# Reordering the tail of the three-branch mixer: where the last attention head, the branch norms and the first output products stand on each engine

## What was changed

The hunks do this:

- PE: head 7 becomes an ordinary call of `head`, with the convolution's variance sum ahead of its transposes. The first output product no longer stands between its turns and its last mixes. `out_pair(1, 0)` comes ahead of `out_pair(0, 1)`, and the weight blocks are laid out to match.
- ACT: it scales all four probability tiles of head 7 (before: two, and DVE the other two). The Hyena squares move from inside head 6 to behind that. The squares of the centred convolution move from DVE to ACT. The root of the convolution's variance comes ahead of the last two copies, and the rounding of output tiles 0 and 1 behind them. The attention root comes ahead of the rounding of tiles 2 and 3.
- DVE: it only centres the convolution, each tile waited for; `mixed(7)` is issued ahead of the wait for the SiLU.
- The sums change banks, and the semaphore counts follow.

```diff
@@ -871,16 +871,16 @@
                                      start=True, stop=True)
 
             def conv_mean():
-                after(ln_in, 2)
-                ones_sum(HYENA_BANKS[1], [conv_acc[:, i, :] for i in range(CT)]).then_inc(ln_sum, 1)
+                after(ln_in, 1)
+                ones_sum(HYENA_BANKS[0], [conv_acc[:, i, :] for i in range(CT)]).then_inc(ln_sum, 1)
 
             def conv_variance():
                 after(ln_squared, 2)
-                ones_sum(HYENA_BANKS[1], conv_squares).then_inc(ln_sum, 1)
+                ones_sum(HYENA_BANKS[0], conv_squares).then_inc(ln_sum, 1)
 
             def hyena_sum():
                 after(norm_squared, 3 + 4)
-                ones_sum(HYENA_BANKS[0], hyena_squares).then_inc(norm_sum, 1)
+                ones_sum(HYENA_BANKS[1], hyena_squares).then_inc(norm_sum, 1)
 
             def out_pair(half, pair):
 
@@ -941,29 +941,23 @@
                 head(5, lambda: run_idle(1, freed=mixed_copied, by=5), first_inverse)
                 head(6, lambda: inverse(1, 1), conv_mean)
                 hyena_sum()
-                turn(7, 0)
-                turn(7, 1)
-                conv_variance()
-                mix(7, 0)
-                mix(7, 1)
-                turn(7, 2)
-                turn(7, 3)
+                head(7, conv_variance, nothing)
+
                 after(probs_ready, 32)
                 after(norm_split, 3 + 2)
+                after(norm_rms, 2)
                 out_pair(0, 0)
                 after(norm_squared, 3 + 7)
-                ones_sum(HYENA_BANKS[1], conv_squares).then_inc(norm_sum, 1)
-                mix(7, 2)
-                mix(7, 3)
-                after(turned_copied, 32)
+                ones_sum(TURN_BANKS[0], conv_squares).then_inc(norm_sum, 1)
+                after(norm_squared, 3 + 5)
                 ones_sum(TURN_BANKS[1], mla_squares, 0, 3)
                 after(norm_squared, 3 + 8)
                 ones_sum(TURN_BANKS[1], mla_squares, 3, 4).then_inc(norm_sum, 1)
-                after(norm_split, 3 + 4)
-                out_pair(0, 1)
                 after(mixed_copied, 8)
                 after(norm_rms, 4)
                 out_pair(1, 0)
+                after(norm_split, 3 + 4)
+                out_pair(0, 1)
                 out_pair(1, 1)
                 after(norm_split, 3 + 8)
                 for half in range(2):
@@ -1456,9 +1450,9 @@
                                          bias=row_shift[:, t:t + 1], accum_out=row_sum[:, t:t + 1]
                                          ).then_inc(probs_ready, 1)
 
-                def over_sums(h, tiles=TT):
+                def over_sums(h):
                     act.wait_ge(row_ready, c.next(row_ready))
-                    for t in range(tiles):
+                    for t in range(TT):
                         nc.scalar.activation(probs[:, h % 2, t, :], probs[:, h % 2, t, :], ACT.Copy,
                                              scale=row_inv[:, t:t + 1]).then_inc(probs_scaled, 1)
 
@@ -1534,23 +1528,24 @@
                 over_sums(5)
                 head(5)
                 over_sums(6)
-                def square_hyena():
-                    act.wait_ge(norm_in, c.next(norm_in))
-                    for i in range(CT):
-                        nc.scalar.activation(hyena_squares[i], y[:, 2 + i, :], ACT.Square).then_inc(norm_squared, 1)
-
-                head(6, square_hyena)
-                over_sums(7, 2)
-                root(HYENA_BANKS[0], CW, mix_rms)
+                head(6)
+                over_sums(7)
+                act.wait_ge(norm_in, c.next(norm_in))
+                for i in range(CT):
+                    nc.scalar.activation(hyena_squares[i], y[:, 2 + i, :], ACT.Square).then_inc(norm_squared, 1)
+                for i in range(CT):
+                    act.wait_ge(ln_centered, c.next(ln_centered))
+                    nc.scalar.activation(conv_squares[i], conv_acc[:, i, :], ACT.Square).then_inc(ln_squared, 1)
+                mla_square(2)
+                root(HYENA_BANKS[1], CW, mix_rms)
                 turned(7, 0)
                 turned(7, 1)
-                mla_square(2)
-                round_off([y_hi[k] for k in (0, 1)])
                 act.wait_ge(ln_sum, c.next(ln_sum, 2))
-                inverse_root(late_rms[:], bank[HYENA_BANKS[1]][:], 1.0 / CW).then_inc(norm_rms, 1)
-                silu_and_sine()
+                inverse_root(late_rms[:], bank[HYENA_BANKS[0]][:], 1.0 / CW).then_inc(norm_rms, 1)
                 turned(7, 2)
                 turned(7, 3)
+                round_off([y_hi[k] for k in (0, 1)])
+                silu_and_sine()
                 for i in range(CT):
                     act.wait_ge(norm_scaled, c.next(norm_scaled))
                     nc.scalar.activation(y[:, i, :], scaled[:, i, :], ACT.Silu,
@@ -1559,11 +1554,11 @@
                     act.wait_ge(ln_out, c.next(ln_out))
                     nc.scalar.activation(conv_squares[i], y[:, i, :], ACT.Square).then_inc(norm_squared, 1)
                 exp_and_log()
-                root(HYENA_BANKS[1], CW, mix_rms)
                 mla_square(3)
                 c.add(mixed_copied, 8)
+                root(TURN_BANKS[0], CW, mix_rms)
+                root(TURN_BANKS[1], T, late_rms)
                 round_off([y_hi[k] for k in (2, 3)])
-                root(TURN_BANKS[1], T, late_rms)
                 round_off([y_hi[k] for k in (4, 5, 6, 7)])
                 for m in range(DC):
                     prepare(m, stage + 1)
@@ -2151,7 +2146,6 @@
                 def hyena_done():
                     y_update(1, 1)
                     dve.sem_inc(norm_in, 1)
-                    dve.sem_inc(ln_in, 1)
 
                 def first_terms():
                     fold(0, 1)
@@ -2170,29 +2164,20 @@
                     y_update(1, 0)
                     dve.sem_inc(ln_in, 1)
 
-                def last_sums_and_centre():
-                    dve.wait_ge(row_ready, c.at(row_ready))
-                    for t in range(2, TT):
-                        nc.vector.tensor_scalar(probs[:, 1, t, :], probs[:, 1, t, :], row_inv[:, t:t + 1], None,
-                                                ALU.mult).then_inc(probs_scaled, c.add(probs_scaled))
+                def centre():
                     dve.wait_ge(ln_sum, c.next(ln_sum, 2) - 1)
                     for i in range(CT):
-                        nc.vector.scalar_tensor_tensor(conv_acc[:, i, :], bank[HYENA_BANKS[1]][:], -1.0 / CW,
-                                                       conv_acc[:, i, :], ALU.mult, ALU.add
-                                                       ).then_inc(ln_centered, c.add(ln_centered))
-                    for i in range(CT):
-                        dve.wait_ge(ln_centered, c.at(ln_centered) + i - 1)
-                        nc.vector.tensor_tensor(conv_squares[i], conv_acc[:, i, :], conv_acc[:, i, :], ALU.mult
-                                                ).then_inc(ln_squared, c.add(ln_squared))
-
-                head(6, branches_done, hyena_done, last_sums_and_centre)
+                        link(nc.vector.scalar_tensor_tensor(conv_acc[:, i, :], bank[HYENA_BANKS[0]][:], -1.0 / CW,
+                                                            conv_acc[:, i, :], ALU.mult, ALU.add), ln_centered)
+
+                head(6, branches_done, hyena_done, centre)
                 factor_ready()
                 scale_tiles([y[:, 2 + i, :] for i in range(CT)], OUT_NORM + 2, mix_rms)
                 remainders((0, 1))
                 factor_ready()
                 scale_tiles([conv_acc[:, i, :] for i in range(CT)], LN_G, late_rms)
+                mixed(7)
                 dve.wait_ge(ln_out, c.next(ln_out, 2))
-                mixed(7)
                 factor_ready()
                 scale_tiles([y[:, i, :] for i in range(CT)], OUT_NORM, mix_rms)
                 remainders((2, 3))
@@ -2628,7 +2613,7 @@
         out.append(block_of(rope(4 * g) + nope(4 * g) + [keys[:, :P], keys[:, P:]] + rope(4 * g + 2)))
         out.append(block_of(nope(4 * g + 2) + [values[:, :P], values[:, P:]]))
     out_half = down_blocks(np.concatenate([w_out[768:], w_out[512:768], w_out[:512]]))
-    return out + [out_half[n] for n in (0, 1, 4, 5, 2, 3, 6, 7)]
+    return out + [out_half[n] for n in (0, 4, 1, 5, 2, 3, 6, 7)]
 
 
 def layer_columns(i):
```

More of the change, by code:

```diff
@@ L86 @@
     "pe": {"taps_summed": 2, "x_updated": 24, "pair_free": 44, "w_split": 158, "x_split": 24, "x_summed": 24, "hidden_split": 44, "tile_free":
-           14, "ln_in": 2, "ln_squared": 2, "layer_loaded": 96, "filt_sine": 4, "spec_free": 4, "even_ready": 8, "signal_ready": 2, "signal_timed": 4, "out_spec_ready": 4,
+           14, "ln_in": 1, "ln_squared": 2, "layer_loaded": 96, "filt_sine": 4, "spec_free": 4, "even_ready": 8, "signal_ready": 2, "signal_timed": 4, "out_spec_ready": 4,
            "norm_summed": 2, "norm_split": 11, "norm_rms": 4, "q_copied": 8, "q_roped": 8, "k_copied": 8,
@@ L92 @@
```

(6 more changed lines are left out.)

## The program it belongs to

```python
def mla_mixer(h_q, h_kv, k_pe, positions, q_norm, w_qb, kv_norm, w_kvb):
    ...
        s = jnp.einsum('bqhd,bkhd->bhqk', qb, k).astype(jnp.float32)
        p = jax.nn.softmax(s, axis=-1).astype(v.dtype)
        return jnp.einsum('bhqk,bkhd->bqhd', p, v)      # 8 heads, 512 channels

def conformer_conv_mixer(h_conv, dw_w, dw_b, ln_g, ln_b):
    a, g = jnp.split(h_conv, 2, axis=-1)
    u = a * jax.nn.sigmoid(g)
    u = depthwise_conv(u, dw_w, dw_b)
    return jax.nn.silu(layernorm(u, ln_g, ln_b))        # 256 channels
```

## Baseline

| | |
|---|---|
| time, median of 3 runs | 3309.3 us (3305.63 to 3311.47) |
| profiled execution | 3305.63 us, span 3303.8 us |
| TensorE matmul busy | 3199.9 us, 97% of the span |
| VectorE, ScalarE, GpSimd busy | 49%, 20%, 61% |
| chain that ended last | PE 84%, DVE 8%, issue 3%, POOL 3%, ACT 1% |
| granted TensorE clock, mean | 0.995 |

### Profiler output for the unedited kernel

How to read it: one execution, slowest core, us unless ns; L and a number is a source line. 1 busy time by engine, 2 the same in 40 slices (tenths; PEclk the granted TensorE clock), 3 DMA queues, 4 the chain that set the end, 5 groups by cost and what they waited for, 6 DMA issues and landing times.

```text
span 3303.8 us, 44432 instructions
## 1 busy us (share of the span) xinstructions
PE 3199.9 (97%) x14486; PEld 2553.0 (77%) x14486; DVE 1627.3 (49%) x1953; ACT 666.8 (20%) x1207; POOL 2001.0 (61%) x1548
## 2 busy tenths in 40 slices
PE   8999998899999999999899999999999999999998
PEld 6788875578887788886568888788777777778886
DVE  6662267643312656138753331565667775543312
ACT  2110126521101111014541100211132232121100
POOL 6566671266666656674156666756566666766665
PEclk9999999999999999999999999999999999999999
DMA  4223320033233222331022233322222222232232
GB/s 156 83 83 96 115 83 26 20 95 96 95 96 123 91 77 90 99 109 54 14 64 95 95 95 96 117 71 70 80 71 77 71 77 71 90 96 95 95 96 82
DMA packets 77434, 281.28 MB, mean 85 GB/s; under 512 B 9383, under 2 KB 9767, under 8 KB 76777
## 3 DMA queue, kind: packets, MB, share of 16 engines
q1 hardware_dynamic: 74016, 268.58, 25.5%
q10 hardware_dynamic: 3272, 10.79, 1.0%
HBM read 277.24 MB, written 2.10 MB: 85 GB/s over the span
## 4 chain that ended last, share of the span: by engine, by line
PE 84%; DVE 8%; issue 3%; POOL 3%; ACT 1%; DVEq 0%; DMA 0%; ACTq 0%; POOLq 0%; SPq 0%
PE bank L517 26%; PE bank L522 25%; PE bank L521 25%; POOL w_lo L456 2%; PE bank L737 1%; DVE x_lo L1755 1%; PE bank L652 1%; PE bank L802 1%; POOL w_hi L450 1%; DVE square_sum L1765 1%; DVE y L1982 1%; DVE xbc L2294 1%; PE bank L631 0%; PE bank L725 0%; DVE x L1775 0%
## 5 line engine op out<-in xcount | busy, mean ns | idle before, releaser
L456 POOL TENSOR_TENSOR w_lo<-raw,w_hi 128x256 fp32r<-128x256 f32 (+1 forms) x1026 | 1434.3, 1419 | 42.0
L450 POOL TENSOR_SCALAR w_hi<-raw 128x1024 fp32r<-128x1024 f32 x504 | 553.7, 1099 | 1229.8 <-PE bank L517 1222.2
L517 PE MATMUL bank<-x_hi,w_hi 128*128 128x512 f32 x2896 | 1150.3, 397 | 43.6 <-DVE x_lo L1755 17.7
L522 PE MATMUL bank<-x_hi,w_lo 128*128 128x512 f32 x2896 | 1131.0, 391 | 0.0
L521 PE MATMUL bank<-x_lo,w_hi 128*128 128x512 f32 x2896 | 1129.9, 390 | 0.0
L517 PEld LDWEIGHTS bank<-x_hi,w_hi 128*128 128x128 f32 x2896 | 545.2, 188 | 189.3 <-issue 74.7
L522 PEld LDWEIGHTS bank<-x_hi,w_lo 128*128 128x128 f32 x2896 | 544.9, 188 | 115.6
L521 PEld LDWEIGHTS bank<-x_lo,w_hi 128*128 128x128 f32 x2896 | 545.6, 188 | 113.3 <-issue 4.1
L517 PE MATMUL bank<-hidden_hi,w_hi 128*128 (+1 forms) x880 | 342.3, 389 | 0.0
L521 PE MATMUL bank<-hidden_lo,w_hi 128*128 (+1 forms) x880 | 342.3, 389 | 0.0
L522 PE MATMUL bank<-hidden_hi,w_lo 128*128 (+1 forms) x880 | 342.3, 389 | 0.0
(11 more groups left out here) (367 smaller groups left out, 2953.7 us busy)
## 6 DMA issues: line engine op xcount, KB each, us to landing
raw<-in_w SPq DMA_DIRECT2D x504, 512.0 KB, 3.5
dft<-in_dft ACTq DMA_DIRECT2D x2, 1536.0 KB, 6.5
out<-x SPq DMA_DIRECT2D x4, 512.0 KB, 2.6
mask<-in_mask ACTq DMA_DIRECT2D x1, 1536.0 KB, 7.3
x<-in_x SPq DMA_DIRECT2D x2, 512.0 KB, 5.5
x<-in_x SPq DMA_DIRECT2D x1, 1024.0 KB, 8.0
filt_cos<-in_dft_filter ACTq DMA_DIRECT2D x2, 512.0 KB, 7.0
filt_sin<-in_dft_filter ACTq DMA_DIRECT2D x2, 512.0 KB, 8.4
```

The costliest lines, as they stand in the source:

```text
L450: nc.gpsimd.tensor_scalar(w_hi[:, s % 2, :], raw[:, s, :], 1.0, 0.0, ALU.mult, ALU.add).then_inc(w_rounded, 1)
L456: rest = nc.gpsimd.tensor_tensor(w_lo[:, s % 2, at], raw[:, s, at], w_hi[:, s % 2, at].bitcast(F32), ALU.subtract)
L517: first = nc.tensor.matmul(out, hi_w, hi, start=start, stop=False)
L522: return nc.tensor.matmul(out, lo_w, hi, start=False, stop=stop)
```

## On the chip

New time over old: 1.0062, so slower.

The changed kernel took 3331.26 us (median; 3327.86 to 3334.83) where the kernel before took 3310.33 us on the same chip (3305.63 to 3311.47). The ratio is 1.0062, with a 95% interval of 1.005 to 1.0075: about 21 us slower. The two profiled executions are 22.5 us apart (3326.3 and 3303.8 us of span). The forecast was 3321 us: the right way, with little more than half the size.

What follows compares the result with a forecast made beforehand. TensorE was taken as the limit only while short VectorE and ScalarE chains feed it. 7.0 us later less 1.0 leaves 6.0 per layer, twice: about 12 us on 3309.3, so 3321 us, between 3313 and 3327.

Steps and rivals of the forecast that it cites:

- ScalarE scales four tiles in about 2.6 us, squares two in 1.2, and the Hyena sum starts 3.7 us late.: Mixer tail, head 7: ScalarE's divisions then Hyena squares start at 621.4, so TensorE's Hyena sum starts near 625.2, not 621.5.
- The first output product starts 7.0 us later.: Mixer tail: rounding of the first output tiles at 633.5, not 626.41; product 3.05 us behind, about 636.5, not 629.46.
- 1.0 us comes back, as the last mixes are done.: Behind the first output product: head 7's last two mixes, 1.0 us, are already done, which leaves 6.0 us of loss.
- GpSimd's wait of 0.9 us stays or shrinks.: Output products: TensorE's 0.9 us wait for GpSimd was claimed to stay the same or get shorter.
- So 5 to 6.5 us per layer.: Whole mixer tail: net loss of 5 to 6.5 us in each of two layers, about 12 us of 3309.3.

Runs made afterwards that it cites:

- back half: Changed kernel with squares, divisions and variance sum put back as before; late mixes, roots, rounding and product order stay changed: 3320.69 us, ratio 1.0034.
- the kernel with the fitted fills: Changed kernel plus idle TensorE products in three waits: 8 ahead of the Hyena sum, 4 each ahead of the first and third output product: 3325.66 us.

## Afterwards

### Why the direction was right and the size too small

The forecast was 12 us slower (3321 us, at most 3327), and the change cost 21 us (3331.26 against 3310.33 us, ratio 1.0062, 1.005 to 1.0075). The main cause is the one forecast: the new order makes TensorE wait. The largest single wait, 3.58 us in each of the two layers, stands ahead of the Hyena sum, for squares that ScalarE makes behind four divisions. With the front half of the change alone (Hyena squares behind four divisions, variance sum ahead of head 7's turns) this wait is there, and the kernel takes 3323.52 us, 0.43% more than before. With the two Hyena squares alone moved back, the first output product comes 3.4 and 4.4 us sooner in the two layers, and the kernel takes 0.44% more than before instead of 0.62%, with intervals that overlap. In the traces the order costs 14.6 us in both layers together. Another 7.2 us, which the forecast didn't have at all, is TensorE running at its lower clock behind waits.

Point by point:

- *ScalarE scales four tiles in about 2.6 us, squares two in 1.2, and the Hyena sum starts 3.7 us late.* Right: 2.56 and 1.13 us, and from the start of the mean's sum (TensorE's sum for the convolution's mean, which the order leaves in its place) to the Hyena sum it is 6.48 us instead of 2.83, 3.65 us more. The convolution's squares were in time; nothing waited for them.
- *The first output product starts 7.0 us later.* The order gave that. Counted from the start of the mean's sum it starts 8.49 us later in layer 0 (19.29 against 10.80), and 9.54 in layer 1 (20.33 against 10.79). Of this 1.69 and 2.74 us are the two sums behind the wait, which run at a lower clock: they take 5.20 and 6.25 us. With the wait filled by idle products they take 3.51 us. What is left is 6.80 us in both layers.
- *1.0 us comes back, as the last mixes are done.* Nearly: from the first output product to the second it is 0.71 us less in layer 0 and 0.74 in layer 1. The wait behind the last sums is 1.97 us instead of 1.51, for the last root.
- *GpSimd's wait of 0.9 us stays or shrinks.* Wrong. It is there (0.89 us), and a second one of 0.75 us follows a product later. The back half of the change makes it: with that half alone it is there (0.77 us), with the front half alone it isn't. Tiles 2 and 3 are now rounded only behind the attention root, so VectorE does its last remainders and scalings while the second and the third output product run. Beside them GpSimd needs about 5.6 us for each of two weight blocks (1.22 + 4.47 and 1.54 + 4.02). Before, only the first of the two took so long (1.20 + 4.49, then 1.06 + 3.57). That VectorE's work is what slows GpSimd is read from this overlap; no run takes that work away by itself. The stretch of both products is 13.04 us instead of 12.15, 0.89 us more.
- *So 5 to 6.5 us per layer.* From the mean's sum to the fourth product the order costs 6.80 - 0.71 + 0.89 = 7.0 us, above the range of this term. At the start of the feed-forward part, which the forecast left out, a wait for VectorE is 2.74 us instead of 2.40 and 2.38, 0.3 us more per layer. With the front half alone it is 2.74 us too, with the back half alone 2.40. Why the front half lengthens it stays open. That makes 14.6 us for two layers instead of 12.
- *TensorE's clock* was no term of the forecast. That is the step that failed: a wait of TensorE was priced at its own length, and what stands behind it at full clock. In the profiled execution the granted clock fell to the lower of its two levels, 1.2 instead of 2.4 GHz, four times in these stretches. Behind the wait of 3.58 us it cost 1.69 and 2.74 us. Behind the wait of 2.74 us, the rest of the start of the feed-forward part took 13.87 us instead of 11.75 in layer 0, 2.1 us more, and 12.42 instead of 11.74 in layer 1, 0.7 us more. Together that is 7.2 us. With the 14.6 us of the order it makes 21.8 of the 22.5 us between the two profiled executions; most of the rest lies outside these stretches. With the order's 14.6 us alone the time would be about 3325 us, inside the forecast's range.

The lower clock isn't only that of one execution. Over 21 executions of the changed kernel the mean granted clock was 0.9916 at a mean of 3329.9 us, over 21 of the kernel before 0.9942 at 3309.0 us. (1 - 0.9916) x 3329.9 = 28.0 us of full-speed clock were withheld, against 19.2. Within the executions of the changed kernel one such microsecond goes with 0.66 us of time. By that the clock carries about 6 of the 21 us, an estimate from a fit, near the 7.2 us of the trace.

That the two sums run slow because of the wait ahead of them is shown by the traces. With the wait unfilled (the whole change, and its front half alone) they took 5.20 us in layer 0 and 6.25 to 6.27 in layer 1. In the three kernels with idle products in that wait they took 3.5 us in both layers. In the times it is likely and not settled: the kernel with the fitted fills took 3325.66 us, but over 3318.77 to 3332.26, and its ratio to the kernel before (1.005, 1.0037 to 1.0063) overlaps that of the change.

The Trainium skill, page "TensorE: Matmul & The Clock Gate", section "Part 1: The HAM clock gate", says that the gate has these two levels for TensorE, throttled unless activity releases it, and that the number of slow matmuls is "run-variable". The trace agrees in this: behind the same wait of 3.58 us the same two sums took 5.20 us in one layer (clock 0.67) and 6.25 us in the other (0.56).

### What to carry to other kernels

When an engine's order is changed, follow the small instructions that feed the bottleneck engine's next sum: two squares of 0.6 us, put behind four divisions, cost TensorE 3.58 us per layer. Price a new wait of TensorE at more than its length, as what stands behind it may run at half clock (here 1.7 and 2.7 us more behind 3.58, and 2.1 and 0.7 behind 2.74), and allow for that in the range upwards. A fill of idle matmuls must be measured before it is trusted: one that was 2.39 us too long gave back nothing.

### What the runs showed of the hardware

The lower clock doesn't come only behind the longest waits. In layer 0 of the changed kernel it also fell at the start of the feed-forward part, inside a wait of 2.74 us that ends at 693.42:

```profile
692.00:700.00 8.00, 6.58 (x16) 5.20 (x17) 6.88 (x8) 5.70 (x9) 3.75 (x2) 0.57 0.12 29
```

The same wait isn't always followed by it. With the two Hyena squares moved back, the same wait of 2.21 us was followed by a product of 5.53 us at a clock of 1.00 in layer 0 and of 6.94 us at 0.78 in layer 1. In the whole change both layers stayed at 1.00 behind that wait. The wait of 2.74 us was followed by the lower clock in both layers of the changed kernel, and in neither with the front half of the change alone. So where the lower clock falls depends on more than the length of the wait ahead of it, and it is one part of the spread of one kernel's executions: 21 of the changed kernel took 3324.51 to 3334.83 us.

A float32 product of 256 columns shows as two passes of 0.22 us (28 passes in 6.21 us), so 14 of them last 6.2 us, not the 3.4 us that were first put on them.
